# A two-layer gated-convolution, retention and mixture-of-experts decoder step: a rebuilt start, per-layer gate and end, with ScalarE copying the convolution tiles

### Which function is being tuned?

```python
def mixer(xn, conv_buf, ret_state, pos, w_in, conv_w, w_conv_out, w_ret_out, w_o, log_gamma):
    z = xn @ w_in                      # 1024 -> 5632
    cb, cc, ch, q, k, v, g, ga, gr = jnp.split(z, cuts, axis=-1)
    conv_out, new_buf = short_conv(cc * ch, conv_buf, conv_w)
    a = (cb * conv_out) @ w_conv_out
    ...                                # rope, retention with decay, normalised heads o
    r = (jax.nn.silu(g) * o) @ w_ret_out
    m = jax.nn.sigmoid(ga) * a + jax.nn.sigmoid(gr) * r
    return m @ w_o, new_buf, new_state

for i in range(DEPTH):                 # 2 layers
    mix, nb, ns = mixer(rms_norm(x, norm_mix_g[i]), ...)
    x = x + mix
    hn = rms_norm(x, norm_ffn_g[i])
    f = swiglu(hn, w_dense_gu, w_dense_down) if i == 0 else moe(hn, ...)   # top 2 of 8 experts
    x = x + f
    gate = jax.nn.sigmoid(rms_norm(x, norm_ple_g[i]) @ w_ple_gate[i])
    x = x + gate * (p[i] @ w_ple[i])
return rms_norm(x, norm_final_g), new_bufs, new_states
```

### What was edited?

At the start the first weight loads wait until x has landed, at most two of the first loads are in flight, the table of constants is loaded behind the fourth chunk and GpSimd's loads stand behind its squares. The first chunks multiply by whi before wlo is there (first_in), and three further PSUM banks serve tiles 3 to 5. In the gate of layer 0 the split of x has a buffer of its own (p2) and so has the gate tile (pg_); the adds to x and the split for layer 1 are made pair by pair, and layer 1's first chunk takes the last two tiles of x at its end (chunk_late). ScalarE, in place of VectorE, copies the eight convolution tiles of each layer. At the end, the last expert turn is handled in halves, the scatter, the adds and the split of x go tile by tile, the last gate has a bank list of its own, its first chunk does both tiles for each k, the column sum stands behind the third tile, and the output goes out in whole rows from three queues. z moves to an address just below fr. The stacked outer products of the retention state (vd, kst) are the same in both kernels.

```diff
+        pg_ = nc.alloc_sbuf_tensor_at("pg_", [128, 8 * T], F32, offset=fr_at)
+        z_at = fr_at - FR * 4
+        z_at -= z_at % 32
+        z = nc.alloc_sbuf_tensor_at("z", [128, FR], F32, offset=z_at)
+        p2 = nc.alloc_sbuf_tensor_at("p2", [128, 16 * T], F32R, offset=z_at)
...
+        ph2t, pl2t = p2t[:, 0:8, :], p2t[:, 8:16, :]
...
+        def pg_tile(l, j):
+            return pgt[:, j, :] if l == 0 else zt[:, 8 + j, :]
...
+        LAST_BANK = (5, 6, 2, 3, 4, 5, 6, 2)
+        PG_BANK = (0, 1, 2, 4, 5, 6, 1, 2)
+        def bank_of(p):
+            j = p - TB[1]["pg"]
+            return PG_BANK[j] if 0 <= j < 8 else p % RING
...
-                return moe_done, 1
+                return moe_done, j + 1
...
+        IN_BANK = {TB[0]["in"] + 3: 4, TB[0]["in"] + 4: 5, TB[0]["in"] + 5: 6}
+        def in_bank(p):
+            return IN_BANK.get(p, bank_of(p))
...
+                        if i < 2:
+                            sp.wait_ge(*((in_x, 32) if i else (in_x0, 16)))
+                        elif i < RAW:
+                            sp.wait_ge(raw_landed[i - 2], 16)
+                        if i == 4:
+                            sp.dma_start(con[:, 256:], A["constants"][:, 256:]).then_inc(in_con, 16)
                         load(b["in"] + i, win[:, :, 256 * i:256 * i + 256])
...
-            for i in range(3):
-                for hf, half in enumerate((out_left, out_right)):
-                    cols = slice(512 * hf, 512 * hf + 512)
-                    sp.wait_ge(half, i + 1)
-                    if i < 2:
-                        sp.dma_start(O["y_prompt"][0, TT * i:TT * i + TT, cols], xtok[:, i, cols]).then_inc(out_sent, 16)
-                    else:
-                        sp.dma_start(O["y_prompt"][0, 2 * TT:SEQ, cols], xtok[0:80, 2, cols]).then_inc(out_sent, 16)
-                        sp.dma_start(O["y_sample"][:, 0, cols], xtok[80:88, 2, cols]).then_inc(out_sent, 16)
-            sp.wait_ge(out_sent, 128)
+            for i in (0, 2):
+                sp.wait_ge(out_left, i + 1)
+                sp.wait_ge(out_right, i + 1)
+                n = min(TT, SEQ - TT * i)
+                sp.dma_start(O["y_prompt"][0, TT * i:TT * i + n, :], xtok[0:n, i, :]).then_inc(out_sent, 16)
+            sp.wait_ge(out_sent, 48)
...
+            pool.memset(ub[:, :, 0:2], 0.0).then_inc(pad_done, 1)
+            pool.wait_ge(pad_done, 1)
+            squares(0)
...
+            pool.wait_ge(out_left, 2)
+            pool.wait_ge(out_right, 2)
+            pool.dma_start(O["y_prompt"][0, TT:2 * TT, :], xtok[:, 1, :]).then_inc(out_mid, 16)
...
+            def sigmoid(j):
+                act.wait_ge(tile_taken, t["pg"] + j + 1)
+                nc.scalar.activation(pg_tile(l, j), pg_tile(l, j), ACT.Sigmoid).then_inc(psig, 1)
             for i in range(4):
+                if i > 0:
+                    sigmoid(2 * i - 1)
                 if not (last and i + AHEAD >= 4):
                     cast(b["pg"] + i + AHEAD, turns)
                 if i == 0:
@@ -654,13 +686,12 @@
                     for k in range(KT):
                         nc.scalar.activation(gdiag[:, k, :], ident, ACT.Copy,
                                              scale=vec[:, GAIN[6] + k:GAIN[6] + k + 1]).then_inc(gdiag_done, 1)
-                if i > 0:
-                    sigmoids(i - 1)
-            sigmoids(3)
+                if i > 0 and not last:
+                    split_x(3, (2 * i - 2, 2 * i - 1))
+                sigmoid(2 * i)
+            sigmoid(7)
             if not last:
-                act.wait_ge(tile_ready, t["pg"] + 8)
-                split_x(3)
+                split_x(3, (6, 7))
...
+            def hi_half(m, i):
+                act.wait_ge(aT_ready, m + 1)
+                cols = slice(256 * i, 256 * i + 256)
+                nc.scalar.activation(actT_h[:, cols], PS[:, 4, cols], ACT.Copy).then_inc(aTh_done, 1)
...
+            act.wait_ge(chunk_begun, RAW * (last * 7 + 6) + b + 5)
+            hi_half(last * 7 + 6, 1)
             for s in range(2):
                 cast(b + 4 + s + AHEAD, last * 7 + 6)
-            outputs(last)
+            for i in range(2):
+                act.wait_ge(*((y_ready, last + 1) if i else (y_left, 1)))
+                nc.scalar.activation(yh[:, 512 * i:512 * i + 512], PS[:, i, :], ACT.Copy,
+                                     scale=sgate[:, 0:1]).then_inc(yh_done, 1)
...
+            split_x(0, range(0, 4))
             cast(0)
-            split_x(0, range(1, 8))
+            split_x(0, range(4, 8))
...
                     cast(slot_chunk(b, s) + AHEAD)
+                    if s == 0:
+                        act.wait_ge(tile_taken, t["conv"])
+                    if s < 2:
+                        for j in range(4 * s, 4 * s + 4):
+                            p = t["conv"] + j
+                            act.wait_ge(tile_ready, p + 1)
+                            nc.scalar.activation(zt[:, j, :], PS[:, p % RING, 0:T], ACT.Copy).then_inc(tile_taken, 1)
...
+            def add(j):
+                n = 8 * l + j
+                dve.wait_ge(psig, n + 1)
+                v.tensor_tensor(pg_tile(l, j), zt[:, 20 + j, :], pg_tile(l, j), ALU.mult).then_inc(pprod, 1)
+                dve.wait_ge(pprod, n + 1)
+                v.tensor_tensor(x[:, j, :], x[:, j, :], pg_tile(l, j), ALU.add).then_inc(x_ready, 1)
+                dve.wait_ge(x_ready, n + 1)
+            def mine(j):
+                take(t["pg"] + j, pg_tile(l, j), rstd[:, :])
             for i in range(4):
+                if i > 0:
+                    mine(2 * i - 1)
+                    add(2 * i - 2)
+                    add(2 * i - 1)
                 if not (last and i + AHEAD >= 4):
                     cast(b["pg"] + i + AHEAD, turns)
                 if i == 0:
                     recip(NORM_OF["ple", l])
-                take(t["pg"] + 2 * i, zt[:, 8 + 2 * i, :], rstd[:, :])
-                if i > 0:
-                    add(i - 1)
-                take(t["pg"] + 2 * i + 1, zt[:, 9 + 2 * i, :], rstd[:, :])
-            add(3)
+                if i > 0 and not last:
+                    split_x(24, 3, 2 * i - 2)
+                mine(2 * i)
+                if i > 0 and not last:
+                    split_x(24, 3, 2 * i - 1)
+            add(6)
+            mine(7)
+            add(7)
             if not last:
-                for j in range(KT):
-                    split_x(24, 3, j)
+                split_x(24, 3, 6)
+                split_x(24, 3, 7)
...
+            def lo_half(m, i):
+                dve.wait_ge(aTh_done, m + 1 + i)
+                cols = slice(256 * i, 256 * i + 256)
+                v.tensor_tensor(actT_l[:, cols], PS[:, 4, cols], actT_h[:, cols].bitcast(F32),
+                                ALU.subtract).then_inc(aTl_done, 1)
...
+                v.tensor_tensor(x[:, j, :], PS[:, LAST_BANK[j], 0:T], x[:, j, :], ALU.add).then_inc(moe_done, 1)
+                if j > 0:
+                    split_x(40, 5, j - 1)
+            split_x(40, 5, 7)
+            dve.wait_ge(moe_done, KT)
+            more_squares()
...
+            def first_split(j):
+                dve.wait_ge(tile_taken, 2 + j)
+                split_x(0, 0, j)
             for j in range(KT):
                 dve.wait_ge(tile_ready, 2 + j)
                 v.tensor_copy(x[:, j, :], PS[:, (1 + j) % RING, 0:T]).then_inc(tile_taken, 1)
-                dve.wait_ge(tile_taken, 2 + j)
-            cast(0)
-            for j in range(KT):
-                split_x(0, 0, j)
-            more_squares()
+                if j >= 2:
+                    first_split(j - 2)
+            first_split(6)
+            first_split(7)
             dve.wait_ge(tile_ready, 10)
             v.tensor_copy(vec[:, 56:80], PS[:, 9 % RING, 128:152]).then_inc(dve_chain, 1)
             n_chain[0] += 1
             v.tensor_copy(cst[:, :, :, :].rearrange("p l k c -> p (l k c)"), PS[:, 9 % RING, 0:128]).then_inc(tile_taken, 1)
+            cast(0)
...
-                        for j in range(4 * s, 4 * s + 4):
-                            p = t["conv"] + j
-                            dve.wait_ge(tile_ready, p + 1)
-                            v.tensor_copy(zt[:, j, :], PS[:, p % RING, 0:T]).then_inc(tile_taken, 1)
-                    else:
+                    if s == 2:
+                        dve.wait_ge(tile_taken, t["gate"])
+                    if s >= 2:
...
+                if tail:
+                    down_chunk(c + 4, g, 0, False, False)
+                    turn(m)
+                    down_chunk(c + 4, g, 1, False, False)
+                else:
+                    down(c + 4, g, first, last)
...
+            for s in range(2):
+                pe.wait_ge(aTl_done, last * 7 + 7 + s)
+                down_chunk(b + 4, last * 7 + 6, s, False, True, halves=s == 1)
+            pe.wait_ge(yl_done, last * 2 + 1)
+            scatter(last, range(4), True)
             pe.wait_ge(yl_done, last * 2 + 2)
```

(136 more changed lines are left out.)

135 lines of the change are left out of this document (52 added, 83 removed).

### What does the profiler show before the change?

How to read it: one execution, slowest core, us unless ns; L and a number is a source line. 1 busy time by engine, 2 the same in 40 slices (tenths; PEclk the granted TensorE clock), 3 DMA queues, 4 the chain that set the end, 5 groups by cost and what they waited for, 6 DMA issues and landing times.

```text
span 1826.8 us, 27978 instructions
## 1 busy us (share of the span) xinstructions
PE 1765.9 (97%) x10593; PEld 1568.5 (86%) x10593; DVE 1440.2 (79%) x1341; ACT 1072.5 (59%) x877; POOL 148.2 (8%) x157
## 2 busy tenths in 40 slices
PE   5999999999989999899999999999999999999987
PEld 5989999999989899778888888888888888888866
DVE  5786676556678766588898988988988989989886
ACT  3334544444443255477777777777777777767753
POOL 3112220000231123100000000000000000000002
PEclk9999999999999999799999999999999999999998
DMA  9555455655654545299999999999999999999950
GB/s 294 190 167 171 157 175 167 196 187 144 206 184 163 173 150 168 71 357 374 330 359 349 350 356 335 362 366 333 353 372 330 357 345 348 364 333 361 369 200 25
DMA packets 278305, 483.71 MB, mean 265 GB/s; under 512 B 7951, under 2 KB 126943, under 8 KB 278235
## 3 DMA queue, kind: packets, MB, share of 16 engines
q1 hardware_dynamic: 275159, 473.07, 74.4%
q0 software_dynamic: 2880, 9.56, 1.9%
q10 hardware_dynamic: 196, 0.11, 0.0%
HBM read 476.83 MB, written 5.87 MB: 264 GB/s over the span
## 4 chain that ended last, share of the span: by engine, by line
PE 88%; DVE 8%; ACT 2%; issue 1%; DMA 1%; POOL 0%; SPq 0%; DVEq 0%; ACTq 0%; POOLq 0%
PE PS L1579 11%; PE PS L1583 11%; PE PS L1582 11%; PE PS L1725 10%; PE PS L1728 10%; PE PS L1729 10%; PE PS L1597 6%; PE PS L1600 6%; PE PS L1601 6%; DVE wlo L1246 3%; PE PS L1559 1%; PE PS L1609 1%; ACT whi L792 1%; DMA raw<-in_w_in 1%; PE PS L1848 1%
## 5 line engine op out<-in xcount | busy, mean ns | idle before, releaser
L1246 DVE TENSOR_TENSOR wlo<-raw,whi 128x2048 fp32r<-128x2048 f32 x450 | 1037.6, 2309 | 248.1 <-ACT whi L792 243.5
L792 ACT ACTIVATE whi<-raw 128x2048 fp32r<-128x2048 f32 x450 | 862.5, 1919 | 413.4 <-PE PS L1725 190.1
L1725 PE MATMUL PS<-xh,whi 128*128 128x264 f32 x1280 | 372.3, 291 | 20.4 <-DVE xl L1252 16.9
L1728 PE MATMUL PS<-xl,whi 128*128 128x264 f32 x1280 | 367.4, 287 | 0.0
L1729 PE MATMUL PS<-xh,wlo 128*128 128x264 f32 x1280 | 366.8, 287 | 0.0
L1579 PE MATMUL PS<-whi,xh 128*128 128x512 f32 x896 | 354.0, 395 | 0.9 <-DVE wlo L1246 0.9
L1583 PE MATMUL PS<-whi,xl 128*128 128x512 f32 x896 | 350.2, 391 | 0.0
L1582 PE MATMUL PS<-wlo,xh 128*128 128x512 f32 x896 | 349.6, 390 | 0.0
L1725 PEld LDWEIGHTS PS<-xh,whi 128*128 128x128 f32 x1280 | 245.7, 192 | 22.9 <-issue 8.3
L1728 PEld LDWEIGHTS PS<-xl,whi 128*128 128x128 f32 x1280 | 246.2, 192 | 0.3
L1729 PEld LDWEIGHTS PS<-xh,wlo 128*128 128x128 f32 x1280 | 244.8, 191 | 0.0
(11 more groups left out here) (268 smaller groups left out, 1706.5 us busy)
## 6 DMA issues: line engine op xcount, KB each, us to landing
raw<-in_w_exp_gu SPq DMA_DIRECT2D x224, 1024.0 KB, 5.4
raw<-in_w_exp_down SPq DMA_DIRECT2D x112, 1024.0 KB, 5.2
raw<-in_w_in SPq DMA_DIRECT2D x44, 1024.0 KB, 5.1
raw<-in_w_dense_gu SPq DMA_DIRECT2D x28, 1024.0 KB, 5.1
raw<-in_w_dense_down SPq DMA_DIRECT2D x16, 896.0 KB, 5.1
raw<-in_w_o SPq DMA_DIRECT2D x8, 1024.0 KB, 5.1
raw<-in_w_ple_gate SPq DMA_DIRECT2D x8, 1024.0 KB, 5.9
scr<-in_state_ret POOLq DMA_DIRECT2D x8, 512.0 KB, 4.8
```

The costliest lines, as they stand in the source:

```text
L792: nc.scalar.activation(whi[:, c % CAST, :], raw[:, c % RAW, :], ACT.Copy).then_inc(hi_done, 1)
L1246: v.tensor_tensor(wlo[:, c % CAST, :], raw[:, c % RAW, :], whi[:, c % CAST, :].bitcast(F32), ALU.subtract).then_inc(lo_done, 1)
L1725: ins = mm(out, wh, ah, start=first, stop=False)
L1728: mm(out, wh, al, start=False, stop=False)
```

### How long did it take before?

| | us |
|---|---|
| launches timed, median (range) | 1825.89 (1825.65 to 1826.8) |
| profiled execution, its own time | 1828.56 |
| its span | 1826.8 |
| TensorE / VectorE / ScalarE / GpSimd busy in the span | 1765.9 / 1440.2 / 1072.5 / 148.2 |
| TensorE busy in 36 to 84 us, 394 matmuls | 47.19 of 48, granted clock 1.00 |
| TensorE busy in 84 to 127 us, 333 matmuls | 41.90 of 43, granted clock 1.00 |
| TensorE busy in 460 to 560 us, 757 matmuls | 93.91 of 100, granted clock 0.97 |
| TensorE busy in 1767 to 1797 us, 104 matmuls | 19.85 of 30, granted clock 0.77 |
| TensorE busy in 1797 to 1812 us, 120 matmuls | 14.51 of 15, granted clock 1.00 |
| TensorE busy in 1812 to 1827 us, 66 matmuls | 6.86 of 15, granted clock 0.88 |

### What was expected?

Outside the edges the prediction took TensorE as the bound, so only its idle or slow time could be won. Gains of 8, 4.5, 1.5 and 8 us sum to 22: 1825.9 - 22 = 1804 us, range 1796 to 1813.

### What happened to the run time?

Run time went down by 1.1%.

The changed kernel takes 1806.44 us (median, 1805.45 to 1807.37), the kernel before 1826.35 us in the same comparison: ratio 0.989, 95% interval [0.9873, 0.9907], 19.9 us less. The profiled execution of the changed kernel has a span of 1803.7 us against 1826.8 before. The following tables divide both spans into eight stretches at the same seven points of the work. These points are: the transposes of the convolution state in layer 0; the centring products of layer 0; the square root for layer 0's gate; the same transposes and products in layer 1; ScalarE's last gate activation of the experts; and the first scaling of the output.

What follows compares the result with a forecast made beforehand.

Steps and rivals of the forecast that it cites:

- Start: First loads and products: x ahead of the weights and high parts used before low ones gain 8 us.
- forecast of the first product: At the kernel's beginning: products from about 15 us instead of 23.09, the first waiting on splits and at half speed.
- Layer 0's gate: At this gate's end: pairwise splits hide most of one 6.1 us wait for the split of x, gaining 4.5 us.
- Convolution tiles: Both layers' convolution: ScalarE's earlier copies save some of 3.9 us of waits, gaining 1.5 us.
- End: Last part: a 3.1 us wait mostly goes and the last gate starts with the first split; 8 us, stores' merging included.
- wait of 3.1 us for VectorE before the scatter: In the kernel's last part: this wait was to go mostly, within a gain of 8 us.
- this sign: Last part: the slow clock, 0.77 from 1767 to 1797 us, was expected to give some of the gain back.
- slower case: Retention slots: ScalarE's copies delay casts 1 us in ten slots, both layers; edges save nothing; some 1835 us; slower: chance 0.02.

### Why was the prediction right in total, and where it was wrong?

The main cause of the 19.9 us is that TensorE, which bounds this kernel, waits less at its two edges and in the two stretches of retention slots (ten slots in each layer, one weight chunk in each), and runs less at half speed at the end and in the slots. In the two profiles, which are 23.1 us apart, it is idle for 14.0 us less and its 10593 products take 9.1 us less. Putting back one part at a time showed the shares. With the old end (new stores kept) the kernel took 1817.8 us instead of 1806.4, with the old start 1813.0, with VectorE copying the convolution tiles 1814.0, with the old order of layer 0's gate 1807.1. These add up to 26.0 us (23.4 by the ratios to the kernel before), less 1.3 for the stores; each ratio has an interval of 3 to 5 us either way, so the sum does not differ clearly from the 19.9. The two profiles give 6.6 us for the start, 6.3 for the retention slots, 9.1 for the end with its stores, 0.4 lost at the gate and 1.5 in the experts' long stretch, which the forecast did not have and which is busy time of the same products (1072.2 and 1070.7 us).

**Start: 8 us forecast, 6.5 measured.** The forecast had x ahead of the weights and high parts before the low ones. Both happened, and the path to layer 0's convolution transposes shortened by 6.6 us (7.4 against the kernel with the old start). The forecast of the first product, 15 us, failed: it came at 18.8. One reason is that x's transposes begin at 11.1 instead of 12.7 us, little earlier for the weights having been held back. The first weight chunk gained more by it: its cast begins at 14.9 instead of 17.4 us. The Trainium skill, page "DMA: Bandwidth & Descriptors", section "Queues, rings and completion order", says that on each DMA engine the descriptors of an issuing engine's queue are consumed in the order of its ring; x was ahead of the weights in SyncE's queue before as well, and that the trace shows only 1.6 us of gain agrees with it. The other reason is an order in the program: VectorE's last copy of x, which frees the first product's bank, stands behind a split that waits for ScalarE, and ScalarE is in its first cast, from 14.9 us; TensorE waits 2.0 us for it. Behind the first product, 4.3 us earlier than before, most of the rest is a wait of 1.7 us for VectorE's takes out of PSUM that is 0.2 us now.

**Layer 0's gate: 4.5 us forecast, none measured.** The forecast was that splitting x pair by pair hides most of TensorE's wait of 6.1 us at the gate's end. This is the step that failed outright. That wait did vanish, and waits of 4.6 and 1.2 us for VectorE's takes (its copies of finished tiles out of PSUM) came in its place; the stretch from this norm's square root to layer 1's convolution transposes went from 109.5 to 109.9 us. With the old order put back it was 109.3, and in a third order, with the splits a round behind the adds, 109.9. From the reciprocal of layer 0's gate norm to that of layer 1's first norm VectorE has 29 to 30 us of work and took 30.7 us for it before. There was 1 us of its time to win: hiding a wait behind other work needs an engine that has idle time there, and VectorE had nearly none. The forecast counted 6 us of VectorE work for 5.8 us of products in each chunk and took this for nearly full, but left out the reciprocal with its Newton step, about 3.5 us, inside the same stretch. In the new orders TensorE got 20 and 27 products ahead by the second reciprocal, and then waited for VectorE to free one of its three PSUM banks. Whether more banks, or less VectorE work, would give the 4.5 us was not tried.

**Convolution tiles: 1.5 us forecast, 3.9 us of waits and some clock measured, 7.5 us timed.** The mechanism was right and the term was mis-sized. The forecast took TensorE's waits for VectorE's copies of these tiles as what could be won, and ScalarE's copies remove all 3.9 us of them (with VectorE's copies put back, 1.9 us in each layer returned), where the forecast counted 1.5. The rest is clock. In six profiles with ScalarE's copies, the slots of layer 0 took 59.2 to 60.8 us and those of layer 1 58.9 to 62.0; in the two with VectorE's copies 61.6 and 63.3, 64.4 and 64.5. The means differ by 6.2 us, 2.3 more than the waits, and that is time in which TensorE is busy at a lower granted clock (0.95 in both layers with VectorE's copies put back). Whether the short waits bring on the slow spells, or chance did in two executions, stays open: the timed executions with VectorE's copies spread over 7.9 us.

**End: 8 us forecast, 9.1 measured.** The size came close, and the way to it did not. From the experts' last gate activation to the first scaling of the output it is 10.4 us less (71.6 to 61.2): TensorE is idle for 5.0 us less (13.2 to 8.1) and busy for 5.4 less (58.4 to 53.1). The forecast read the last gate as beginning 8.1 us after the first split, at 1785.2 us, and let it begin with the first split instead. But it did so before as well: its first product came 0.6 us after the first split began, at 1777.7 us. What stood in the way was VectorE's squares of x between the fifth split and the sixth, a wait of 3.2 us, and adds for all eight tiles ahead of the first split, 1.8 us. Both waits are gone, and so are one of 2.1 us in the last expert turn and one of 1.7 us for a take in the gate. The wait of 3.1 us for VectorE before the scatter, which the forecast expected mostly to go, stayed (2.4 and 0.5 us). The wait before the final product grew from 0.8 to 4.1 us, because the adds after the late reciprocal are now VectorE's chain; the forecast had named that. The rest is clock. In the kernel with the old end the clock stood at 0.51 for 17 us, in which 52 products ran; a product steps by 0.22 us there and by 0.12 at full speed, some 5 us. In the changed kernel it stays at 1.00 until the wait of 4.1 us, and is 0.81 behind it, from 1786 us. The forecast had this sign wrong: it took the slow clock as something that would give back a part. With one wait added to the changed kernel, so that TensorE idles 5.0 us before the last gate, the stretch grew by 6.9 us: the 5.0, and 1.9 from a clock at half for the next 4.1 us. The Trainium skill, page "TensorE: Matmul & The Clock Gate", section "What's actually happening", says that the throttled clock (1.2 GHz) is the array's default and that activity releases it to 2.4 GHz; the two steps of this trace, 0.22 and 0.12 us for 264 columns, agree with these two levels. The new stores, from three queues and in whole rows, are no gain: from the first scaling to the end of the span it is 8.8 us, in all seven profiles that have them, and 7.5 before.

So the total came out, 1806.4 against 1804, in part by luck: misses of opposite sign cancelled. The gate brought 4.5 us less and the start 1.5 less, the convolution copies 2.4 to 6 us more, and the end came near its size by waits and a clock that the forecast had not seen.

The forecast's slower case does not add up: a cast late by 1 us in each of ten slots in both layers is 20 us, which makes 1846 us and not 1835. Nothing of it came, as the slots are 2.3 and 4.0 us shorter.

### What carries over to other kernels?

Before an order of instructions is changed to hide a wait, add up the busy time of the engine that would have to do the hiding, over the whole stretch from one fixed point to the next, with its long single operations: where it was 97% busy, as here, the wait only moved. Before a product on the chain is taken for the first of its group, look for the first one in the engine's timeline: the product at 1785.2 us stood behind a second wait, and the gate had begun at 1777.7. Copies out of PSUM belong to an engine that isn't on the chain at that moment, and were worth the whole of the wait they ended, 3.9 us. Where the bounding engine has a clock that falls in idle time, price a wait near the end as its length plus the slow products behind it, here 1.9 us after 5 us idle and some 5 us in an end with several waits.

### What did the runs show of the hardware?

- TensorE drops to half speed for spells inside a stretch in which it is hardly idle: in layer 1's slots, idle for 0.4 us of 60, the same instructions took 58.9, 60.4 and 62.0 us in three executions, at granted clocks of 1.00, 0.97 and 0.94. In a spell the granted clock is 0.50 (640 to 641 us of the changed kernel), and one spell costs 1.5 us.
- In the first products of the changed kernel, from 18.8 to 21.6 us, the step is 0.22 us while the view by stretch gives a granted clock of 1.00 (18.8 to 22 us): at the very start the step is the better witness.
- The stores: in the changed kernel the last one is issued at 1797.07 us and the span ends at 1803.7; before, the last of eight was issued at 1824.05 and the span ended at 1826.8. No run separated the queue from the size.
